# A two-layer hybrid encoder: packed gate logits, moved norm row, router sums and w_out pieces, expert passes without empty products and with whole down units

**Profiler page.** The page is one execution under the profiler, slowest core; times in us unless marked ns, Lnnn a source line. Parts: engine busy times, 40 slices in busy tenths (PEclk is TensorE's granted clock), DMA queues, the critical chain, the costliest instruction groups (busy, mean ns, idle before and its releaser), DMA issues.

```text
span 1568.7 us, 22563 instructions
## 1 busy us (share of the span) xinstructions
PE 1301.0 (83%) x9928; PEld 829.8 (53%) x9928; DVE 337.7 (22%) x800; ACT 221.4 (14%) x431; POOL 110.0 (7%) x83
## 2 busy tenths in 40 slices
PE   7999999999668697788689999899977757757767
PEld 6578988884225352343247668688633313323324
DVE  1145630121010110101113367411211011011012
ACT  1312211211000000000011042221110100010011
POOL 1220301000200000000001013210000000000000
PEclk9999999999789897998899999899998889889888
DMA  9532028448999999999996320283699999999995
GB/s 364 203 144 92 21 104 350 190 161 354 414 421 421 415 414 422 416 418 421 421 404 264 107 109 3 87 351 154 255 421 418 421 421 419 422 422 419 422 422 221
DMA packets 93174, 483.53 MB, mean 308 GB/s; under 512 B 4640, under 2 KB 5152, under 8 KB 47136
## 3 DMA queue, kind: packets, MB, share of 16 engines
q1 hardware_dynamic: 93088, 482.25, 76.1%
HBM read 481.19 MB, written 1.05 MB: 307 GB/s over the span
## 4 chain that ended last, share of the span: by engine, by line
PE 49%; issue 31%; DMA 14%; SPq 2%; DVE 2%; ACT 1%; POOL 0%; PEldq 0%; PEld 0%; POOLq 0%; DVEq 0%
PE bank L399 13%; DMA ring<-in_w_up 11%; PE bank L408 5%; PE bank L680 4%; PE bank L939 4%; PE bank L978 3%; PE bank L437 2%; PE bank L888 2%; PE bank L911 2%; PE bank L913 2%; DMA ring<-in_w_down 2%; PE bank L449 2%; PE bank L970 1%; PE bank L498 1%; PE bank L992 1%
## 5 line engine op out<-in xcount | busy, mean ns | idle before, releaser
L939 PE MATMUL bank<-ring,work 128*32 128x512 f32 x1952 | 301.9, 769 | 204.3 <-DMA ring<-in_w_up 137.2
L939 PEld LDWEIGHTS bank<-ring,work 128*32 128x32 f32 x1952 | 80.0, 136 | 401.0 <-issue 362.2
L399 PE MATMUL bank<-front,ring 128*128 128x256 f32 x704 | 154.7, 380 | 0.0
L399 PEld LDWEIGHTS bank<-front,ring 128*128 128x128 f32 x704 | 133.1, 190 | 18.6 <-issue 1.0
L978 PE MATMUL bank<-ring,work 128*32 128x512 f32 x1024 | 117.3, 596 | 15.8 <-ACT work L1710 10.2
L1429 DVE TENSOR_TENSOR work<-work,bank 128x512 f32<-128x512 f32 x16 | 11.0, 688 | 486.0 <-PE bank L939 486.0
L1434 DVE TENSOR_TENSOR xT<-xT,bank 128x512 f32<-128x512 f32 x64 | 44.0, 688 | 232.7 <-PE bank L992 232.7
L408 PE MATMUL bank<-ring,front 128*128 128x512 f32 x192 | 83.8, 594 | 0.0
L978 PEld LDWEIGHTS bank<-ring,work 128*32 128x32 f32 x1024 | 29.8, 109 | 82.8 <-issue 58.1
L970 PE MATMUL bank<-xT,const 128*128 128x256 f32 x320 | 73.3, 384 | 0.0
L888 PEld LDWEIGHTS bank<-work,xn 128*128 128x128 f32 x576 | 66.0, 192 | 10.9 <-issue 10.8
(11 more groups left out here) (336 smaller groups left out, 1352.3 us busy)
## 6 DMA issues: line engine op xcount, KB each, us to landing
ring<-in_w_up SPq DMA_DIRECT2D x64, 2048.0 KB, 29.7
ring<-in_w_gate SPq DMA_DIRECT2D x58, 2048.0 KB, 25.1
ring<-in_w_down SPq DMA_DIRECT2D x48, 2048.0 KB, 27.4
ring<-in_w_down SPq DMA_DIRECT2D x32, 1024.0 KB, 22.8
ring<-in_w_in SPq DMA_DIRECT2D x10, 2048.0 KB, 16.2
ring<-in_w_out SPq DMA_DIRECT2D x4, 2048.0 KB, 7.9
ring<-in_mem_w_q SPq DMA_DIRECT2D x4, 2048.0 KB, 7.9
ring<-in_mem_w_o SPq DMA_DIRECT2D x4, 2048.0 KB, 20.8
```

The source lines that it names most:

```text
L399: mm = pe.matmul(b[:, q * T:(q + 1) * T], w[:, ch, (f + q) * P:(f + q + 1) * P], rhsT[:, ch, :], start=ch == 0, stop=ch == DC - 1)
L939: mm = pe.matmul(bank[3 + part][e * SLOTS:(e + 1) * SLOTS, :], xg[:, ch, e * SLOTS:(e + 1) * SLOTS], w[e // 2][:, e % 2, q * DE:(q + 1) * ...
```

**Old kernel.**

- median of 3 runs: 1569.79 us
- the profiled execution: its time, its span: 1570.53 us, 1568.7 us
- mean granted TensorE clock: 0.924 of full speed
- PE, DVE, ACT, POOL busy: 83%, 22%, 14%, 7% of the span
- read from HBM: 481.19 MB
- mixer of layer 0, its expert stage: until about 345 us, until about 815 us
- mixer of layer 1, its expert stage: until about 1110 us, until about 1556 us
- transfer rate at 350 to 360, 360 to 370, 370 to 380, 380 to 390 us: 34, 422, 425, 420 GB/s
- transfer rate at 1120 to 1130, 1130 to 1140, 1140 to 1150 us: 269, 424, 421 GB/s
- transfer rate at 1530 to 1540, 1540 to 1550, 1550 to 1560 us: 418, 324, 1 GB/s
- 32 TensorE instructions of 128*128 weights by 512 columns (L408): 13.83 us
- 32 of 128*32 weights by 512 columns (L939, L978), unhindered: 3.64 us

**Task.**

```python
for l in range(DEPTH):                      # DEPTH = 2, x is (1, 256, 1024)
    h = rmsnorm(x, mix_norm_g[l])
    p_a, p_b, p_c, p_d, p_ab = jnp.split(h @ w_in[l], IN_SPLITS, axis=-1)   # p_ab: the last 16 columns
    y_a = neighbourhood_attention(...); y_b = retention_mixer(...)
    y_c = multiscale_pool(...);         y_d = gated_deltanet_mixer(..., p_ab, ...)
    x = x + jnp.concatenate([y_a, y_b, y_c, y_d], axis=-1) @ w_out[l]
    x = x + memory_cross_attention(rmsnorm(x, mem_q_norm_g[l]), rmsnorm(mem, mem_kv_norm_g[l]), ...)
    x = x + hierarchical_moe(rmsnorm(x, ffn_norm_g[l]), w_group[l], b_group[l], w_router[l], b_router[l],
                             w_gate[l], w_up[l], w_down[l])
return rmsnorm(x, final_norm_g)

# in hierarchical_moe, expert e: (1024 -> 512 -> 1024), 6.3 MB of float32 weights
y = (silu(xb @ w_gate[e]) * (xb @ w_up[e])) @ w_down[e]
```

**Modification.**

- Gate logits: the 16 columns of w_ab were multiplied token by token, eight products of 16 columns for each half of the tokens. Now four products of 32 weight columns stand side by side in the four column groups, twice; ScalarE copies the four partial results (`abX`), and one product with a constant (`fold`) for each half of the tokens adds them and brings tokens on the partitions.
- Norm row: the products that spread the norm's factors over the partitions come behind the value products instead of ahead of them.
- Parameters: their three transfers are issued ahead of units 2 and 3 of the mixer.
- Router: the sums of squares of chunks 0 and 1 are multiplied ahead of the wait for the last piece of x, chunks 0, 1 are no longer multiplied behind it, and the router's last products come before the first turn of x.
- Layer 1's partial sums of w_out have another order: two instead of four ahead of the inversion, three instead of one at the end of the delta rule; GpSimd adds the last three only behind the delta rule's output, and VectorE adds each piece as soon as its own partial sums are in.
- Delta rule: the start of the inversion comes ahead of an evacuation; the multiply with the gate comes ahead of the multiply with the reciprocal root.
- Expert passes: the ten empty products are gone, and all down units are fetched whole.

```diff
@@ transfers of a mixer
-                for n in range(AHEAD, NSLOT):
-                    sp.dma_start(unit_tile(n), unit_source(l, n)).then_inc(mix.unit_in[slot(n)], 16)
                 sp.dma_start(ring_params, a["ring_params"][l]).then_inc(mix.params_in, 16)
...
                 sp.dma_start(router_in, a["kept_params"][l, :, KEPT - ROUTER:KEPT]).then_inc(mix.params_in, 16)
+                for n in range(AHEAD, NSLOT):
+                    sp.dma_start(unit_tile(n), unit_source(l, n)).then_inc(mix.unit_in[slot(n)], 16)
@@ TensorE, start of a mixer
                 sums_by_token(by_chunk(xnf), "a")
+                unit(U_DVG)
+                feature_major(U_DVG, 0, xnT, "v", "dv")
                 pe.wait_ge(mix.rstds, 1)
                 on_every_partition(token_rstd, "row")
-                unit(U_DVG)
-                feature_major(U_DVG, 0, xnT, "v", "dv")
                 pe.wait_ge(mix.params_in, 48)
+                b = fill("a")
+                for two in range(2):
+                    for g in range(4):
+                        ch = 4 * two + g
+                        mm = pe.matmul(b[32 * g:32 * (g + 1), 0:T], ring_params[:, 16 * ch:16 * ch + 32], xnT[:, ch, :], start=two == 0, stop=two == 1)
+                end("a", mm, "abX")
                 wg = ring3(U_DVG, 512)
                 for t in range(TT):
                     b = fill("a")
                     for ch in range(DC):
                         pe.matmul(b[:, 0:W], xnT[:, ch, t * P:(t + 1) * P], wg[:, ch, W:2 * W], start=ch == 0, stop=ch == DC - 1)
-                    for ch in range(DC):
-                        mm = pe.matmul(b[:, W:W + 16], xnT[:, ch, t * P:(t + 1) * P], w_ab[:, ch, :], start=ch == 0, stop=ch == DC - 1)
+                    need("abX")
+                    mm = pe.matmul(b[:, W:W + 16], abX[:, t * P:(t + 1) * P], fold, start=True, stop=True)
                     end("a", mm, f"gate{t}", (U_DVG,))
@@ TensorE, partial sums of w_out in layer 1
+        MIX_PARTS = [((0, 1), 0), ((0, 1), 1)] + [((2, 3), i) for i in range(4)] + [((4, 5), i) for i in range(3)] + [((0, 1), 2), ((4, 5), 3), ((0, 1), 3)]
...
-                        mixed_by((2, 3) if k < 4 else (4, 5), k % 4, "a", "part", ("yB", "yC"))
+                        for n in range(k + 2, k + 3 if k < 7 else 12):
+                            mixed_by(*MIX_PARTS[n], "a", "part", ("yB", "yC"))
@@ TensorE, router
+                    if i == 3:
+                        pe.wait_ge(mix.summed, 3 + own_memory)
+                        for ch in range(2):
+                            for t in range(TT):
+                                pe.matmul(b[:, 72 + t:73 + t], sq[:, ch, t * P:(t + 1) * P], ones[:, 0:1], start=False, stop=False)
                     need(f"x_mem{i}")
...
-                    for ch in (0, 1, 6, 7):
+                    for ch in (6, 7):
                         for t in range(TT):
                             mm = pe.matmul(b[:, 72 + t:73 + t], sq[:, ch, t * P:(t + 1) * P], ones[:, 0:1], start=False, stop=ch == DC - 1 and t == 1)
...
+                end("v", route(routed, 3), "routed")
                 turn_back(0)
-                end("v", route(routed, 3), "routed")
                 turn_back(1)
@@ TensorE, down projection of an expert pass
                     for c4 in range(4):
-                        if c4 == 2:
-                            for k in range(10):
-                                pe.matmul(bank[5][:, 0:T], ident, xT[:, 0, :], start=True, stop=True)
                         if c4 % 2 == 0:
                             w = [unit(8 + c4 + two) for two in range(2)]
-                        if odd and c4 == 3:
-                            pe.wait_ge(moe.last_rows_in, 32 * (it // 2) if pairs is None else 32 * pairs + 32)
@@ VectorE, end of the delta rule
-                v.wait_ge(mix.gdn_rstd, 1)
-                own(v.tensor_tensor(g3, g3, wide(stat[:, 0:8], HD), ALU.mult))
                 v.wait_ge(mix.gdn_silu, 1)
-                v.tensor_tensor(gdn_o[:, 0:512].rearrange("p (t k) -> p t k", t=TT), gdn_o[:, 0:512].rearrange("p (t k) -> p t k", t=TT),
-                                projv[:, :, PG_D:PG_D + W], ALU.mult).then_inc(mix.gdn_done, 1)
+                own(v.tensor_tensor(gdn_o[:, 0:512].rearrange("p (t k) -> p t k", t=TT), gdn_o[:, 0:512].rearrange("p (t k) -> p t k", t=TT),
+                                    projv[:, :, PG_D:PG_D + W], ALU.mult))
+                v.wait_ge(mix.gdn_rstd, 1)
+                v.tensor_tensor(g3, g3, wide(stat[:, 0:8], HD), ALU.mult).then_inc(mix.gdn_done, 1)
@@ GpSimd, layer 1
-                    add_parts(4, 11)
+                    add_parts(2, 9)
                 g.wait_ge(mix.gdn_var, 1)
                 g.tensor_tensor(stat[:, 0:8], stat[:, 8:16], mhalf[:, 0:8], ALU.pow).then_inc(mix.gdn_rstd, 1)
                 if not own_memory:
-                    add_parts(11, 12)
+                    g.wait_ge(mix.gdn_done, 1)
+                    add_parts(9, 12)
@@ transfers of an expert pass
-                        if n < 22:
-                            expert_unit(n, first)
-                        elif n == 23:
-                            last_down_units(first)
+                        expert_unit(n, first)
```

More of the change, by code:

```diff
@@ L52 @@
                       ("blocks", P), ("ones", P), ("before", P), ("rot_a", TT * HD), ("rot_b", TT * HD),
-                      ("slot", SLOTS), ("eight", EPG), ("halves", 2), ("fulls", T // SLOTS - 1)):
+                      ("slot", SLOTS), ("eight", EPG), ("fold", 16), ("halves", 2), ("fulls", T // SLOTS - 1)):
     CONSTS[_name] = (_at, _width)
@@ L95, in constant_tables @@
     put("fulls", np.broadcast_to(SLOTS * np.arange(1, T // SLOTS), (P, T // SLOTS - 1)))
+    put("fold", (p % 32)[:, None] == np.arange(16)[None, :])
     put("halves", np.stack([p < 64, p >= 64], 1))
@@ L183, in __init__ @@
         self.extra_in = [one(f"extra_in{k}") for k in range(EXTRA)]
-        self.last_rows_in = one("last_rows_in")
         self.sel_built, self.selw_built, self.sel_turned, self.selwT_ready, self.x_added = one("sel_built"), one("selw_built"), one("sel_turned"), one("selwT_ready"), one("x_added")
@@ L261, in encoder @@
         rot_b = c("rot_b").rearrange("p (t k) -> p t k", t=TT)
-        halves = c("halves")
+        halves, fold = c("halves"), c("fold")
         projv = proj.rearrange("p (t k) -> p t k", t=TT)
@@ L291, in encoder @@
         gdn_o = xnf[:, 1024:2048]
+        abX = small[:, 0:T]
         state = small[:, 0:256].rearrange("p (d f e) -> p d f e", d=2, f=2)
@@ L611, in _ @@
                 else:
-                    for i in range(2):
-                        mixed_by((0, 1), i, "a", "part", ("yA",))
+                    mixed_by(*MIX_PARTS[0], "a", "part", ("yA",))
                 need("retS3")
@@ L644, in _ @@
                 else:
-                    for i in range(2, 4):
-                        mixed_by((0, 1), i, "a", "part", ("yA",))
+                    mixed_by(*MIX_PARTS[1], "a", "part", ("yA",))
                 b4 = unit_col(BETA)
@@ L843, in route @@
                         return
-                    pe.wait_ge(mix.summed, 3 + own_memory)
                     pe.wait_ge(mix.squares, 8 + 4 * own_memory)
-                    for ch in (0, 1, 6, 7):
+                    for ch in (6, 7):
                         for t in range(TT):
@@ L1217, in _ @@
                     taken(v.tensor_tensor(lT[:, 8 * d:8 * d + 8, :], b[:, :].rearrange("p (u k) -> p u k", u=8), lT[:, 8 * d:8 * d + 8, :], ALU.mult))
-                b = take()
-                taken(v.tensor_tensor(yT[:, 2:4, :], b[:, :].rearrange("p (c t) -> p c t", c=2), wide(cols[:, 0:2], T), ALU.mult))
+                v.wait_ge(*filled["yB"])
                 for d in range(2):
@@ L1223, in _ @@
                     v.tensor_tensor(o, again(eye, 8), o, ALU.subtract).then_inc(mix.inv0_ready, 1)
+                b = take()
+                taken(v.tensor_tensor(yT[:, 2:4, :], b[:, :].rearrange("p (c t) -> p c t", c=2), wide(cols[:, 0:2], T), ALU.mult))
                 b = take()
@@ L1308, in _, with add_to_x @@
                 v.tensor_scalar(stat[:, 8:16], stat[:, 0:8], 1.0 / HD, EPS, ALU.mult, ALU.add).then_inc(mix.gdn_var, 1)
+                v.wait_ge(mix.gdn_silu, 1)
+                own(v.tensor_tensor(gdn_o[:, 0:512].rearrange("p (t k) -> p t k", t=TT), gdn_o[:, 0:512].rearrange("p (t k) -> p t k", t=TT),
+                                    projv[:, :, PG_D:PG_D + W], ALU.mult))
                 v.wait_ge(mix.gdn_rstd, 1)
-                own(v.tensor_tensor(g3, g3, wide(stat[:, 0:8], HD), ALU.mult))
-                v.wait_ge(mix.gdn_silu, 1)
-                v.tensor_tensor(gdn_o[:, 0:512].rearrange("p (t k) -> p t k", t=TT), gdn_o[:, 0:512].rearrange("p (t k) -> p t k", t=TT),
-                                projv[:, :, PG_D:PG_D + W], ALU.mult).then_inc(mix.gdn_done, 1)
+                v.tensor_tensor(g3, g3, wide(stat[:, 0:8], HD), ALU.mult).then_inc(mix.gdn_done, 1)
```

(26 more changed lines are left out.)

**Effect.** Faster: a run takes 0.65% less time than it did.

The changed kernel takes 1560.65 us (median of 5 runs, 1559.75 to 1562.64) beside 1570.89 us for the kernel before in the same session (1568.9 to 1573.3): 10.2 us less, ratio 0.9935 with a 95% interval of 0.992 to 0.9949. The profiled execution has a span of 1559.3 us against 1568.7 us, so the two traces show 9.4 us of it.

A forecast was written before the change was run, and what follows sets the result against it. Transfers were taken to bound the expert stretches, TensorE and short chains the mixers. The terms -7 - 3 - 3.5 - 3.6 + 5 = -12 us gave 1558 us, range 1551 to 1567.

The forecast's parts named there:

- Transfers set the pace of the expert stages: Expert stretches: transfers set the pace (421 to 425 GB/s), so work taken out mid-pass counts only at the pass's end.
- Start of the mixers: Norm row behind value products, parameters earlier, w_ab as 32-column products: token products 7 us earlier in layer 0, 3 in layer 1.
- End of the delta rule in layer 1: One multiply moved ahead of the root, GpSimd kept off it, two more partial products filling TensorE's idle time: some 3.5 us.
- Router: Four fewer sum products (half of 1.77 us) and a turn of 0.9 us behind it: near 1.8 us a layer.
- 5 us lost at the ends of the expert stages: Idle TensorE slows products without empty ones; whole units start the third down chunk later: about 2.5 us per stage end.
- The way to the slower side: Slots come free some 3 us later in each of 16 passes, costing 48 us against 17 gained: near 1600 us; slower 0.06.

**Why the prediction was right, and where it missed.**

The forecast was 1558 us with a range of 1551 to 1567; the kernel took 1560.65 us. The main cause of the gain is that waits and superfluous products went away in the mixers, where TensorE and short chains set the pace, and that partial sums moved into an idle time of TensorE. With the mixers changed alone the kernel takes 1557.0 us instead of 1570.4, 13.4 us less: some 7.0 from the start of the mixers, 4.1 from the order of the partial sums and 1.9 from the router, the exchanged multiplies and the other small parts. The expert stages then give 3.7 us of it back, mainly because without the empty products TensorE idles before the last down products of a stage and does them at a low clock (0.55 and 0.70 of full speed, with the empty products 1.00). The sum came out nearer than its terms: the mixers' terms add up to 17.1 us of gain where 13.4 were measured, and the loss in the expert stages was put at 5 where it was 3.7, so that part of the one error hid the other.

- **Transfers set the pace of the expert stages, so removing ten products from each pass wins nothing there.** Right. TensorE's busy time fell by 56 us, and the transfer rate stayed at 416 to 422 GB/s.
- **Start of the mixers, 7 us in layer 0 and 3 in layer 1.** Right in the places, a little large in the sum. The two traces show 7.0 and 3.2 us, but with the former start put back the token products of layer 0 began at 44.19 us and not at 46.20, and the whole kernel was 7.0 us slower, not 10. The terms named for layer 0 add up to 6.3 us (1.15 + 2.37 + 3.7 - 0.9); not among them is that the gate products behind the wait for the parameters ran at a low clock, 5.40 us where 3.72 were needed. This wait with the slow products behind it is in two of the three traces with the former start.
- **End of the delta rule in layer 1, 3.5 us.** The mechanism was right, the size too small. From the last products of the recurrence to the end of the products behind it the two traces have 21.35 and 16.58 us, 4.8 less. Most of it is the clock: the products behind the idle time fell from 10.13 to 7.14 us. Holding GpSimd back brought the multiply from 1.74 to 0.69 us, and the exchange of the two multiplies, with the former order of the partial sums put back, 0.4 us. One source was missing in the sum: one partial sum fewer ahead of retention's products let them start 1.4 us earlier. With the former order put back the kernel was 4.1 us slower.
- **Router, 1.8 us a layer.** This step failed by half. Only the turn of x behind the last router products was won. The four sum products moved ahead of the wait fill the place that the turn had filled, so they cost their 0.86 us of TensorE as before: eight instructions in 1.03 us ahead of the last router products and eight in 1.03 behind them, where sixteen took 1.93. In layer 0 the stretch from the third router group to the end of the sums shrank by about 0.8 us; router, multiplies and the other small parts alone made the whole kernel 1.9 us faster, where the sum had 3.6 for the router alone.
- **5 us lost at the ends of the expert stages, by low clock and by a later start of the third down chunk with whole units.** The size was near: the stages are 2.8 and 2.7 us longer in the traces, and 3.7 us is what they cost in the medians. Of the two causes the clock is shown. With the ten empty products back the time was 1555.81 us, and in layer 0 the down products started at the same moment (803.61 against 803.90 us) and took 3.64 us instead of 6.57. A later start was seen in layer 1 alone: 438.7 to 439.3 us after the first gather in the four kernels with whole units, 437.8 to 438.9 in the three with halves and empty products; in layer 0 it is 464.5 to 465.5 and 464.8 to 465.3. The medians show no cost of whole units: with the halves back and no empty products the kernel took 1560.09 us, as the third chunk was early but the fourth came after 4.67 us of idle time, and its 16 instructions took 3.64 us instead of 1.92.
- **Not in the sum at all:** where the granted clock falls. Layer 0's cross-attention took 1.5 us longer after the change with the same instructions, and the stretch from router to first gather in layer 1 1.6 us longer than before, where the granted clock was 0.72 (1084 to 1096 us).
- **The way to the slower side, slots freed late in all 16 passes, 48 us.** It did not come. The transfers held their rate, 416 to 422 GB/s in the full slices of both stages and 414 to 422 before.

The Trainium skill, "TensorE: Matmul & The Clock Gate", section "HAM oscillation — how this bites in real kernels", describes a kernel in which each wait for a transfer puts TensorE back to the low clock, so that the work behind each wait starts slow. This case agrees, with 6.57 us against 3.64 for the same 32 instructions, the down products that end layer 0's expert stage, behind a wait of 5.11 us against one of 1.01.

**What to carry to other kernels.**

In a stage that waits for transfers, empty products win nothing in the middle and may still pay at its end: what stands behind the last transfer is on the path, and TensorE must be at full clock when that transfer lands. Ask of every such pad not how busy it keeps the engine, but whether useful work behind it ends the stage; the best of the kernels here (1555.81 us) keeps the empty products and takes the rest of the change, and running them only in each stage's last pass would serve as well by this reasoning, which was not tried. Splitting a transfer to start earlier brought 0.6 us in the median here, which may be nothing, as the engine then idles for the second part. Useful work that can be moved (partial sums) is a better filler than empty products, and moving it out of a place where it stood in the way wins a second time (1.4 us ahead of retention's products).

**What the runs showed of the hardware.**

**One identical stretch meets the low clock in one kernel and not in the next.** The granted clock and busy times of cross-attention in layer 0, first in the kernel before and then in the changed one (columns: stretch, length, busy time of PE, PEld, DVE, ACT, POOL, granted clock, DMA share, GB/s):

```profile
290.00:295.00 5.00, 3.07 (x17) 2.25 (x16) 3.58 (x10) 3.64 (x13) 0.00 (x0) 1.00 0.72 256
295.00:300.00 5.00, 5.00 (x30) 4.35 (x28) 1.20 (x3) 2.41 (x6) 0.00 (x0) 1.00 0.77 321
```

```profile
283.00:288.00 5.00, 3.07 (x16) 2.23 (x15) 3.53 (x10) 3.63 (x13) 0.00 (x0) 0.96 0.72 259
288.00:293.00 5.00, 5.00 (x21) 4.32 (x21) 1.24 (x3) 1.87 (x4) 0.00 (x0) 0.70 0.77 326
```

The instructions and the idle time ahead are the same, with 3.07 us busy out of 5; the stretches are taken 7 us apart, as the changed kernel is that much ahead. Once the clock stays at 1.00 (2.4 GHz), once the mean falls to 0.70, between the two levels, and the stretch takes 1.5 us more. The Trainium skill, "TensorE: Matmul & The Clock Gate", section "What's actually happening", says that the same kernel sees a different number of slow products at its start from run to run; here it is seen in the middle, between kernels. So a place in one pair of traces is uncertain by up to 4 us: from token products to first router products of layer 1 five kernels with the same work there took 222.95, 223.55, 224.42, 225.61 and 226.94 us. Small parts are better judged by medians, or by a short stretch that comes out alike in several traces.

**A VectorE multiply slows beside GpSimd, and the other way round.** The multiply of 128x512 elements takes 0.69 us alone, and 1.74 us in the kernel before and 1.67 in the one with the former order of partial sums, where a GpSimd addition starts 0.07 and 0.13 us ahead of it. The Trainium skill, "GPSIMD Engine Reference", section "1. Specifications", says that GpSimd shares its SBUF interface with VectorE where VectorE reads two SBUF inputs, as this multiply does; the trace agrees. In the kernel before, and below it in the changed one:

```profile
1004.77 1.65 POOL L1815 TENSOR_TENSOR dsm<-dsm,mhalf 128x8 f32<-128x8 f32 x1
1006.39 1.26 POOL L1798 TENSOR_TENSOR xT<-xT,ring 128x512 f32<-128x512 f32 x1
1006.46 1.74 DVE L1310 TENSOR_TENSOR xn<-xn,dsm 128x512 f32<-128x512 f32 x1 [1.76 <-POOL dsm L1815]
```

```profile
995.85 0.68 DVE L1317 TENSOR_TENSOR xn<-xn,ring 128x512 f32<-128x512 f32 x1
996.01 2.02 POOL L1826 TENSOR_TENSOR dsm<-dsm,mhalf 128x8 f32<-128x8 f32 x1
```

In the changed kernel a multiply that starts 0.16 us ahead of GpSimd keeps its 0.68 us, and it is GpSimd's small power function (128x8 elements) that takes 2.02 us instead of 1.65. In each of these cases the engine that started later was the slower one.
